# Down pairs of the experts' weights asked for on ScalarE's DMA queue

## The diff under test

Pairs 0 to 5 are still asked for by SyncE, before the experts begin. From pair 6 on, `load_d` and `refill_down` stand in ScalarE's list, and the requests go through ScalarE's own DMA queue. SyncE's list keeps the units. ScalarE reads the experts' numbers itself. Its requests stand between its gates: ahead of the gate of a half those whose pairs are done before that half's last unit, behind it the rest, and the copy of an expert's result lies ahead of the request that follows its last pair. Buffers, their number, TensorE's order and all semaphores are the same.

```diff
@@ -427,6 +427,14 @@
                 turns = {1: (5,), 2: (6,), 4: (7,), 5: (8,), 7: (9, 10)}
             return [(e, p) for p in turns.get(k, ())]
 
+        def read_experts(eng, expert):
+            for p in range(1, E):
+                expert[p] = eng.value_load(chosen_expert[0:1, p:p + 1], min_val=1, max_val=E - 1)
+
+        def chosen_rows(eng, expert, src, p, i, n):
+            at = eng.snap(expert[p] * n + i, min_val=n, max_val=E * n - 1)
+            return src[bass.ds(at, 1)].rearrange("u p n -> (u p) n")
+
         block = ctx.enter_context(nc.Block())
 
 
@@ -500,26 +508,15 @@
                 sp.dma_start(m_all[:, h, :], m_rows[h:h + 1, :].broadcast_to([P, T])).then_inc(in_m, 16)
             u13 = A["moe13"].rearrange("(u p) n -> u p n", p=P)
             u2 = A["moe2"].rearrange("(u p) n -> u p n", p=P)
-
             expert = {}
-
-            def read_experts():
-                for p in range(1, E):
-                    expert[p] = sp.value_load(chosen_expert[0:1, p:p + 1], min_val=1, max_val=E - 1)
-
-            def chosen_rows(src, p, i, n):
-                at = sp.snap(expert[p] * n + i, min_val=n, max_val=E * n - 1)
-                return src[bass.ds(at, 1)].rearrange("u p n -> (u p) n")
 
             def load_u(n, u):
                 p, i = divmod(u, 2 * KD)
-                src = chosen_rows(u13, p, i, 2 * KD) if p else u13[u]
+                src = chosen_rows(sp, expert, u13, p, i, 2 * KD) if p else u13[u]
                 sp.dma_start(w13[unit_slot(n, u)], src.rearrange("p (w q n) -> p w q n", w=2, q=4)).then_inc(in_u[unit_slot(n, u)], 16)
 
-            def load_d(n, v):
-                p, i = divmod(v, NB)
-                src = chosen_rows(u2, p, i, NB) if p else u2[v]
-                sp.dma_start(w2t[(PAIRED * n + v) % DSLOTS], src).then_inc(in_d[(PAIRED * n + v) % DSLOTS], 16)
+            def first_pair(v):
+                sp.dma_start(w2t[v], u2[v]).then_inc(in_d[v], 16)
 
             def refill_unit(n, u):
                 ahead = OVER_SLOTS if n else USLOTS
@@ -530,11 +527,6 @@
             def refill_up(n, g):
                 for k in range(KD):
                     refill_unit(n, g * KD + k)
-
-            def refill_down(n, pair):
-                if pair + DSLOTS < PAIRED:
-                    sp.wait_ge(m_d, PAIRED * n + pair + 1)
-                    load_d(n, pair + DSLOTS)
 
             def first_refills():
                 for g in range(STAGES):
@@ -543,24 +535,16 @@
                         if g * KD + k == LAST:
                             sp.wait_ge(m_u, LAST + 1)
                             sp.dma_start(wrow, A["wf"].broadcast_to([P, D])).then_inc(in_wf, 16)
-                        for e, p in pairs_behind(g, k):
-                            refill_down(0, NB * e + p)
-                for p in range(5, NB):
-                    refill_down(0, NB * (E - 1) + p)
 
             def refills(n):
                 refill_up(n, 0)
                 for e in range(E):
                     refill_up(n, 2 * e + 1)
-                    for p in range(5):
-                        refill_down(n, NB * e + p)
                     if e < E - 1:
                         refill_up(n, 2 * e + 2)
-                    for p in range(5, NB):
-                        refill_down(n, NB * e + p)
 
             load_u(0, 9)
-            load_d(0, 3)
+            first_pair(3)
             sp.wait_ge(p1, 4)
             sp.dma_start(wo1, A["l1_w_out"].rearrange("(k p) n -> p k n", p=P)).then_inc(in_wo1, 16)
             sp.wait_ge(p1, 8)
@@ -569,30 +553,27 @@
             sp.wait_ge(nd_done, 8)
             for i in range(4):
                 load_u(0, i)
-            load_d(0, 5)
+            first_pair(5)
             sp.wait_ge(wo1_part, WP0 + 1)
             load_u(0, 8)
             sp.wait_ge(wo1_part, WP0 + 2)
-            load_d(0, 0)
+            first_pair(0)
             sp.wait_ge(y1_done, 8)
-            load_d(0, 4)
+            first_pair(4)
             sp.wait_ge(wo_done, 8)
-            load_d(0, 1)
-            load_d(0, 2)
+            first_pair(1)
+            first_pair(2)
             sp.wait_ge(flag_done, 1)
             over = sp.value_load(flag[0:1, 0:1], min_val=0, max_val=1)
-            read_experts()
+            read_experts(sp, expert)
             first_refills()
             with sp.If(over != 0):
                 sp.wait_ge(in_wf, WF0 + 16)
                 for n in range(1, PASSES):
-                    read_experts()
+                    read_experts(sp, expert)
                     sp.wait_ge(m_u, UNITS * n)
                     for i in range(OVER_SLOTS):
                         load_u(n, i)
-                    sp.wait_ge(m_d, NB * E * n)
-                    for v in range(DSLOTS):
-                        load_d(n, v)
                     refills(n)
                 sp.wait_ge(m_u, UNITS * PASSES)
                 sp.dma_start(wrow, A["wf"].broadcast_to([P, D])).then_inc(in_wf, 16)
@@ -1565,22 +1546,48 @@
                     if i or e == E - 1:
                         ins.then_inc(m_yout, 1)
 
+            u2 = A["moe2"].rearrange("(u p) n -> u p n", p=P)
+            expert = {}
+
+            def load_d(n, v):
+                p, i = divmod(v, NB)
+                src = chosen_rows(act, expert, u2, p, i, NB) if p else u2[v]
+                act.dma_start(w2t[(PAIRED * n + v) % DSLOTS], src).then_inc(in_d[(PAIRED * n + v) % DSLOTS], 16)
+
+            def refill_down(n, e, ps):
+                for p in ps:
+                    if NB * e + p + DSLOTS < PAIRED:
+                        act.wait_ge(m_d, PAIRED * n + NB * e + p + 1)
+                        load_d(n, NB * e + p + DSLOTS)
+
             def experts(n):
                 if n:
+                    act.wait_ge(m_d, PAIRED * n)
+                    for v in range(DSLOTS):
+                        load_d(n, v)
                     gathered(n, 0)
                 gate(n, 0)
                 if n:
                     scatter_matrices(n)
                     gathered(n, 1)
+                if n == 0:
+                    refill_down(n, 0, (0, 1, 2))
                 gate(n, 1)
                 if n:
                     gathered(n, 2)
+                refill_down(n, 0, (3, 4) if n == 0 else range(5))
                 for e in range(E):
                     if e < E - 1:
+                        if n == 0:
+                            refill_down(n, e, (5, 6, 7, 8))
                         gate(n, 2 * e + 2)
-                    if e < E - 1:
+                        refill_down(n, e, (9,) if n == 0 else range(5, 10))
                         expert_out(n, e)
+                        refill_down(n, e, (10,))
+                        if n == 0:
+                            refill_down(n, e + 1, (0, 1, 2))
                         gate(n, 2 * e + 3)
+                        refill_down(n, e + 1, (3, 4) if n == 0 else range(5))
 
             gathered(0, 0)
             act.wait_ge(rt_exp_in, 1)
@@ -1592,10 +1599,12 @@
                 ins.then_inc(xs_done, 1)
             act.wait_ge(flag_done, 1)
             over = act.value_load(flag[0:1, 0:1], min_val=0, max_val=1)
+            read_experts(act, expert)
             experts(0)
             with act.If(over != 0):
                 for turn in range(1, PASSES):
                     expert_out(turn - 1, E - 1)
+                    read_experts(act, expert)
                     experts(turn)
                 expert_out(PASSES - 1, E - 1)
                 act.wait_ge(m_sc, adds(PASSES, 0))
```

## What the kernel has to compute

```python
def moe_swiglu(xn, w_router, w1, w3, w2):
    ...
    logits = (xt @ w_router).astype(jnp.float32)
    top_logit, top_idx = lax.top_k(logits, TOP_K)
    gates = jax.nn.softmax(top_logit, axis=-1)
    ...
    def expert_block(args):
        xb, e = args
        return swiglu(xb, w1[e], w3[e], w2[e])
    ...

def reference(x, ...):
    ...
    for layer in range(DEPTH):
        if layer % 2 == 0:
            x = even_layer(x, *layer_params[layer])
        else:
            x = odd_layer(x, *layer_params[layer])
    return rms_norm(x, final_norm)
```

## The kernel as it stood

| | |
|---|---|
| median of 3 runs | 1195.6 us (1195.18 to 1196.11) |
| the profiled execution's own time | 1193.21 us |
| its span, first to last instruction | 1191.4 us |
| TensorE busy (matmul) | 1158.4 us, 97% of the span |
| ScalarE busy | 160.6 us, 13% |
| bytes moved by DMA | 359.48 MB, of them 347.26 MB on q1 |
| mean granted TensorE clock | 0.991 of full speed |

### Profiler output for the unedited kernel

How to read it: one execution, slowest core, us unless ns; L and a number is a source line. 1 busy time by engine, 2 the same in 40 slices (tenths; PEclk the granted TensorE clock), 3 DMA queues, 4 the chain that set the end, 5 groups by cost and what they waited for, 6 DMA issues and landing times.

```text
span 1191.4 us, 25483 instructions
## 1 busy us (share of the span) xinstructions
PE 1158.4 (97%) x11675; PEld 886.9 (74%) x11675; DVE 282.2 (24%) x683; ACT 160.6 (13%) x345; POOL 53.4 (4%) x58
## 2 busy tenths in 40 slices
PE   7999899999999999999999999999999999999995
PEld 6889878888888888874587666667768876676651
DVE  5756544000000266442210110110110111011003
ACT  4416211000000125423000000000000000000001
POOL 0012000100000000000101000010010010000010
PEclk9999799999999999999999999999999999999999
DMA  9700095475100717668999999999999999999994
GB/s 344 292 1 2 3 372 210 145 279 177 54 1 1 301 55 308 281 276 330 399 425 422 427 424 424 424 422 424 425 423 424 424 424 425 424 423 425 424 419 188
DMA packets 65410, 359.48 MB, mean 302 GB/s; under 512 B 5160, under 2 KB 14896, under 8 KB 37392
## 3 DMA queue, kind: packets, MB, share of 16 engines
q1 hardware_dynamic: 61616, 347.26, 71.7%
q0 software_dynamic: 3232, 10.36, 2.2%
q10 hardware_dynamic: 448, 0.17, 0.1%
HBM read 350.94 MB, written 6.83 MB: 300 GB/s over the span
## 4 chain that ended last, share of the span: by engine, by line
PE 93%; DMA 4%; DVE 1%; issue 0%; ACT 0%; DVEq 0%; SPq 0%
PE ps L673 93%; DMA W<-in_moe 4%; DMA W<-in_l_w_in 0%; PE ps L735 0%; DVE W L1782 0%; DVE xn L2192 0%; PE ps L1062 0%; ACT S L1606 0%; DVE W L1808 0%; DVE S L1786 0%; ACT S L1381 0%; PE ps L1100 0%; DVE W L1817 0%; DVE W L1804 0%; DVE xn L2117 0%
## 5 line engine op out<-in xcount | busy, mean ns | idle before, releaser
L673 PE MATMUL ps<-W,S 128*32 128x352 f32 (+4 forms) x6904 | 562.8, 466 | 9.6 <-DMA W<-in_moe 5.8
L673 PEld LDWEIGHTS ps<-W,S 128*32 128x32 f32 (+2 forms) x6904 | 374.3, 111 | 177.1 <-issue 69.3
L673 PE MATMUL ps<-xn,W 128*128 128x256 f32 (+1 forms) x1392 | 307.6, 380 | 0.0
L673 PEld LDWEIGHTS ps<-xn,W 128*128 128x128 f32 (+1 forms) x1392 | 263.0, 190 | 39.9 <-issue 3.3
L2132 DVE TENSOR_TENSOR S<-S,ps 128x352 f32<-128x352 f32 x44 | 22.9, 521 | 532.8 <-ACT S L1548 529.5
L673 PE MATMUL ps<-S,W 128*128 128x256 f32 (+2 forms) x648 | 140.8, 375 | 7.0 <-DMA W<-in_l_w_in 7.0
L673 PE MATMUL ps<-S 128*32 128x352 f32 (+4 forms) x1520 | 133.5, 454 | 2.9 <-DMA S<-in_moe 2.5
L673 PEld LDWEIGHTS ps<-S,W 128*128 128x128 f32 (+2 forms) x648 | 117.4, 192 | 23.5 <-issue 8.0
L673 PEld LDWEIGHTS ps<-S 128*32 128x32 f32 (+1 forms) x1520 | 81.9, 113 | 39.1 <-issue 20.9
L1548 ACT ACTIVATE S<-ps 128x352 f32<-128x352 f32 x44 | 18.7, 462 | 557.4 <-PE ps L673 554.6
L1871 DVE TENSOR_TENSOR S<-S,ps 128x256 f32<-128x256 f32 x20 | 8.4, 421 | 194.6 <-ACT S L1458 194.6
(11 more groups left out here) (296 smaller groups left out, 406.2 us busy)
## 6 DMA issues: line engine op xcount, KB each, us to landing
W<-in_moe SPq DMA_DIRECT2D x116, 1408.0 KB, 27.5
W<-in_moe SPq DMA_DIRECT2D x60, 1024.0 KB, 28.3
S<-in_moe SPq DMA_DIRECT2D x28, 1024.0 KB, 28.7
W<-in_l_ffn_w SPq DMA_DIRECT2D x12, 2048.0 KB, 10.4
S<-in_moe SPq DMA_DIRECT2D x12, 1408.0 KB
W<-in_l_ffn_w SPq DMA_DIRECT2D x6, 1536.0 KB
W<-in_l_w_in SPq DMA_DIRECT2D x4, 2048.0 KB, 20.3
W<-in_l_w_out SPq DMA_DIRECT2D x2, 4096.0 KB, 23.2
```

Source lines behind the costliest of these rows:

```text
L673: return nc.tensor.matmul(o, l, r, start=start, stop=stop, **kw)
```

## Timing with the edit

New time over old: 1.0048, so close to no change.

The changed kernel takes 1200.9 us in the median of five runs (1198.8 to 1203.1), beside 1195.6 for the kernel before on the same chip: a ratio of 1.0048, 95% interval 1.0037 to 1.0058, so 4.4 to 6.9 us slower. The forecast was +7.7 us, 1203.3. The profiled execution took 1203.08 us, with a span of 1201.3; it is the slowest of its five, and the profiled execution before lies 2.4 us under its median, so the 9.9 us between the two are more than the medians show.

The account below looks back on a forecast made before the run. Transfers were taken to bound the kernel from 566 us almost to the end; unit 127 landing at 1172.2, then its matmuls and eight pairs, end at 1188.5 instead of 1180.8: 1195.6 + 7.7 = 1203.3 us, range 1194 to 1211.

Parts of the forecast that it names:

- SyncE's relief and ScalarE's requests, both 0: SyncE losing 82 pair requests gains 0; ScalarE issuing them at 0.33 us each between its gates costs 0.
- the rival of slow requests on ScalarE: ScalarE's requests wait over 7 us for SyncE's and delay 15 gates, 15 us a us: 1218; chance 0.03.
- One packet for one: Two busy queues alternate 8 KB pair rows with 11 KB unit rows: pairs get 42% of the rate, 5.8 us each.
- Pairs land 6 to 8 us after the asking: On their own queue, which empties between requests, pairs land some 6 to 8 us after being asked for, instead of 32.
- Unit 127 lands at 1172.2: At the end, the last unit's landing: 1155.3 + 12.3 (five passing pairs) + 2.45 (sixth pair) + 2.1 (y_rows).
- the 2.45 us of pair 85: At the end, the sixth pair just passes unit 127 too and pushes it back by 2.45 us (bounds 0 and 2.45).
- y_rows: GpSimd's loads at the end now finish before unit 127; some 0.9 MB behind 1155.3 adds 2.1 us to its landing.
- The last eight pairs at 1.72 us without a wait, end at 1188.5: Behind unit 127's 2.37 us of matmuls, eight pairs follow at 1.72 us each without waits, ending at 1188.5; before, 1180.8.
- The middle, a few us of waiting for units and 0 for the end: After the small expert TensorE may wait a few us for a unit (bounds 0 and 3), adding 0 to the end.
- the rate stayed at 424 GB/s: Faster rival: two queues feed the DMA engines better between 566 and 1179; with 2.5% more rate, 1188; chance 0.09.
- pairs did pass units: No-change rival: pairs get only their third of the bytes or queues drain in asking order; unit 127 at 1155.3, 1195.6; chance 0.17.
- the clock cost 1.7 us in one profile and not 16.3: Clock rival: waits before unit 127 drop the clock, the last 16.3 us of matmul about double, 1219.6; chance 0.05.

Follow-up runs that it names:

- e_last_sp: The changed kernel with the last expert's eleven pairs (77 to 87) asked for by SyncE in its own line: 1195.4 us against 1194.4, ratio 1.0005.
- e_rows4k: The changed kernel with each of ScalarE's pair loads cut into two transfers of 4 KB rows instead of one of 8 KB: 1203.8 us against 1194.8, ratio 1.0067.
- e_units5k: The changed kernel with each unit load cut into two transfers of 5.5 KB rows instead of one of 11 KB: 1209.8 us against 1194.8, ratio 1.0116.
- e_after_again: The changed kernel, nothing altered, run once more beside the experiments: 1201.9 us against 1194.8, ratio 1.0060.
- e_last_act: The kernel before, with only the last expert's eleven pairs (77 to 87) asked for by ScalarE on its own queue: 1200.2 us, ratio 1.0042.
- e_order: The kernel before with its single queue, only the request for unit 127 moved behind that for pair 84: 1203.5 us against 1194.4, ratio 1.0079.

## Looking back

### Why the prediction was right

**SyncE's relief and ScalarE's requests, both 0: right.** The rate stayed at 424 GB/s to 1150, and e_last_sp leaves 71 requests on ScalarE at a ratio of 1.0005. This also settles the rival of slow requests on ScalarE for this kernel. In e_rows4k, with twice as many requests and pairs that land late, ScalarE was held for up to 7.4 us at a request. That goes with the prediction's reading that some ten loads fill a queue: up to twelve could be out there, six in the changed kernel.

**One packet for one: right.** The DMA queues of the changed kernel in 993.5 to 997.5, while a pair is in transfer (packets, MB, share):

```profile
q1 hardware_dynamic: 93, 0.93, 55.8%
q10 hardware_dynamic: 92, 0.75, 44.8%
```

As in the earlier trace rows the numbers are level and the bytes follow the rows' length. It is so for all 75 pairs asked for between 600 and 1140: from 4.5 us behind the request to 2 us ahead of the landing they have 11080 packets on q10 and 10805 on q1. e_rows4k and e_units5k moved the landing of pairs the way this says, from 12 to 15 us to 24 to 27 (652 to 804) and from 11.2 to 9.5 (804 to 1063). By the Trainium skill (DMA: Bandwidth & Descriptors, section Queues, rings and completion order) each DMA engine takes a packet from one queue and then one from the next. The trace agrees so far as the counts, 93 and 92, are level. The Trainium skill, on that page, gives some 9 to 17 descriptors as typical for a packet; what the profile counts as a packet of q10 is 0.75 MB over 92, 8.2 KB, one row of a pair, and level counts don't tell after how many of them an engine changes queue.

**Pairs land 6 to 8 us after the asking: too little.** It was 11. The transfer was sized right, but it starts late: pair 62 is asked for at 989.4; in the first 4 us behind that q10 moved 42 packets of 0.22 MB in all, and in the next 4 us 92 of 0.75 MB. Why the start takes so long the runs don't show. It made the sixth pair (85) land 1.5 us behind unit 127 and not ahead; all but 0.05 MB of it had passed all the same.

**Unit 127 lands at 1172.2: right in time, in part by luck.** It landed at 1172.66 in the profile after, and at 1173.2, 1172.6 and 1172.6 in e_after_again, e_last_act and e_order. The runs bear out the five pairs that pass it, but not the other terms of the sum one by one:

- In e_order pair 85 stands behind unit 127 in the one queue and lands at 1175.0, and the unit comes no earlier for that. So the 2.45 us of pair 85 can't be read off.
- For y_rows, 10.1 us at 1.61 MB in 12 us are 1.4 MB and not 0.9. The trace has 0.98 MB of q0 behind 1155.3, so 0.9 was near by luck. In the changed kernel the last of y_rows landed at 1174.3, behind the unit and not ahead.
- The start of the sum moves from run to run: in e_last_sp, with the old order at the end, unit 127 landed at 1158.5 and not at 1155.3.
- The sum takes the full rate to the end, but 262 GB/s were moved in 1160 to 1172. It was so in the kernel before, later:

```profile
1172.00:1181.00 9.00, 7.24 (x64) 1.51 (x56) 0.00 (x0) 0.10 (x1) 0.00 (x0) 1.00 0.32 131
```

At 131 GB/s these 9 us moved 1.2 MB, while three pairs of 1.05 MB landed in them, 2.45 us apart: the rest of their bytes had come earlier. So 2.45 us at the end reads as the pace of those DMA engines that are behind, not as the rate of all 16. Why some are behind, the runs don't show.

**The last eight pairs at 1.72 us without a wait, end at 1188.5: right, with the end 1 to 2 us late.** From 1180.22 to 1190.70 six of them pass, 1.72 each and 0.2 of drain. The end was 1190.7, and 1189.5 in e_after_again. In the former the clock took 1.7 us: unit 127 and two pairs needed 7.70 us, and 6.01 in e_after_again, where it held. **The tail, 10.6: right.** 1201.3 - 1190.7.

**The middle, a few us of waiting for units and 0 for the end: right.** TensorE waited 0.96 and 3.02 us for units at 720 and 727, 4.0 in all, just over the bound of 3. e_last_sp waits 0.28 and 3.03 us at the same places and ends with the kernel before.

**The sum.** +7.7 was forecast; measured were +5.3 (4.4 to 6.9) and, in the second comparison, +7.1 (5.1 to 9.3). Of the rivals none came true: the rate stayed at 424 GB/s, pairs did pass units, ScalarE's requests took 0.34 us in the median, and the clock cost 1.7 us in one profile and not 16.3. The mechanism is shown; the size is too large beside the first and right beside the second, and the runs don't tell which of them is nearer to what the change costs. A part of the 7.7 is the profiled execution before, from which it was worked out and which lies 2.4 us under its median: its last pair ends at 1180.8, while in e_last_sp, profiled at its median, it ends at 1182.9, which is 6.6 us ahead of e_after_again, also profiled at its median.

### What to carry over

Here requests moved to another engine's queue kept the rate and lost the order. Where transfers bound the kernel, ask which load overtakes which, row for row, and what lies behind the one that is overtaken; the price is the work that used to hide under the last transfers, and here it is paid only at the end, where nothing is left to catch up with. The seven experts before the last could be moved for nothing that could be measured, and eleven requests cost everything.

### What the runs showed of the hardware

Two queues that the DMA engines serve together shared them by packets (93 and 92 in 4 us), and a packet was one row of these loads, so the length of a row set a queue's share of the bytes: halving it turned landings of 12 to 15 us for pairs and 46 for units, in 652 to 804, into 24 to 27 and 11. Loads in twice as many requests with rows half as long lowered the whole rate with the DMA engines as busy as before: from 424 to 418 GB/s in e_units5k, and in e_rows4k to between 416 and 421 from 717 to 1111. At the end of the queues the DMA engines did not run dry together: 262 GB/s at a share of 0.64 in 1160 to 1172. A wait of 12.2 us on TensorE (e_order) was followed by a granted clock of 0.82 in 1172 to 1181, as one of 3.6 us was by 0.81: the longer wait cost no more.
